# Gate matmuls on 64 rows of one head with both gates' weights, the tanh of input gates across partitions, and the norm sum one job later

## The edit

The weights of a block are stored without the zeros: rows 0 to 63 hold [recurrence | input] of the first head, rows 64 to 127 [input | recurrence] of the second, 128 columns each. A matmul takes the 64 rows of one head and gives both gates of it in one bank: of head 0 the recurrence gate on partitions 0 to 63 and the input gate on 64 to 127 of gates_0; of head 1 the other way round in gates_1. ScalarE takes the tanh in four activations of 64 partitions, of which the input gates' are read from one half of the partitions and written to the other. GpSimd's memset and SyncE's wait for it go. norm_sum(g + 1) stands behind job 6 instead of behind gate 3.

```diff
--- before.py
+++ after.py
@@ -303,7 +303,7 @@
             conv_both, hs, rope, room, hT, squares, x, k_f, kk, v_f, mask, q_raw, q_swap, q_cos, gl, qq, q8, idx, loaded, stored, keys_split, load_chunk, split_hi, split_lo, blocks,
             w_lo, job_done, own_done):
 
-    gate_w = room("gate_weights", [P, 2, LC, P])
+    gate_w = room("gate_weights", [P, LC, P])
     xpad = room("xl_behind_its_past", [P, LC, TAPS - 1 + G])
     xc = room("convolved", [P, XC, G])
     r_tanh = room("recurrence_gate", [P, G])
@@ -327,7 +327,7 @@
         gate_ps = [ctx.enter_context(nc.psum_tensor(f"gates_{n}", [P, 512], F32)) for n in range(2)]
         norm_ps = ctx.enter_context(nc.psum_tensor("norm_sums", [P, 512], F32))
 
-        consts_in, ident_in, gate_in, gate_clear = sem("constants_in"), sem("identity_in"), sem("gate_weights_in"), sem("gate_weights_cleared")
+        consts_in, ident_in, gate_in = sem("constants_in"), sem("identity_in"), sem("gate_weights_in")
         x_in = [[sem(f"x_in_{b}_{q}") for q in range(4)] for b in range(2)]
         rope_in = sem("rope_in")
         sp_a, sp_d, lam_d, lam_a = sem("softplus_dve"), sem("softplus_act"), sem("lambda_sums_ready"), sem("lambda_exp_ready")
@@ -375,10 +375,10 @@
                 for n in range(1, 3):
                     load_chunk(sp, n)
 
-                sp.wait_ge(gate_clear, 1)
                 for n in range(2):
                     for h in range(2):
-                        sp.dma_start(gate_w[h * HD:h * HD + HD, n, :, h * HD:h * HD + HD],
+                        at = (n ^ h) * HD
+                        sp.dma_start(gate_w[h * HD:h * HD + HD, :, at:at + HD],
                                      io["gate_w"][n, :, h].rearrange("c i j -> i c j")).then_inc(gate_in, 16)
                 for n in range(3, 6):
                     load_chunk(sp, n)
@@ -442,7 +442,6 @@
 
             @block.gpsimd
             def _(pool):
-                pool.memset(gate_w[:], 0.0).then_inc(gate_clear, 1)
                 pool.wait_ge(job_done, N_KEPT * LAST)
                 pool.memset(q_swap[:], 0.0).then_inc(q_set, 1)
 
@@ -494,8 +493,10 @@
                     act.wait_ge(gates_done, LC * g + c + 1)
                     wait_if_any(act, lru_done, g)
                     wait_if_any(act, decay_ready, LC * g + c)
-                    A.activation(hs[:, c], gate_ps[1][:, 0:G], ACT.Tanh, bias=half_b[:, LC + c:LC + c + 1], scale=0.5)
-                    link(A.activation(r_tanh[:], gate_ps[0][:, 0:G], ACT.Tanh, bias=half_b[:, c:c + 1], scale=0.5))
+                    for h, (own, other) in enumerate(((slice(0, HD), slice(HD, P)), (slice(HD, P), slice(0, HD)))):
+                        A.activation(hs[own, c], gate_ps[h][other, 0:G], ACT.Tanh, bias=half_b[own, LC + c:LC + c + 1], scale=0.5)
+                        ins = A.activation(r_tanh[own], gate_ps[h][own, 0:G], ACT.Tanh, bias=half_b[own, c:c + 1], scale=0.5)
+                    link(ins)
                     A.nop().then_inc(gates_used, 1)
                     A.activation(quot[:, c], r_tanh[:], ACT.Tanh, bias=half_sp[:, c:c + 1], scale=half_sp[:, c:c + 1])
                     A.activation(decay[:, c], r_tanh[:], ACT.Exp, bias=neg_half_sp[:, c:c + 1], scale=neg_half_sp[:, c:c + 1]).then_inc(decay_ready, 1)
@@ -749,8 +750,9 @@
                         pe.wait_ge(gate_in, 64)
                     pe.wait_ge(xc_ready, LC * g + c + 1)
                     wait_if_any(pe, gates_used, LC * g + c)
-                    for n in range(2):
-                        ins = T.matmul(gate_ps[n][:, 0:G], gate_w[:, n, c], xc[:, (LC * g + c) % XC], start=True, stop=True)
+                    for h in range(2):
+                        rows = slice(h * HD, h * HD + HD)
+                        ins = T.matmul(gate_ps[h][:, 0:G], gate_w[rows, c], xc[rows, (LC * g + c) % XC], start=True, stop=True)
                     ins.then_inc(gates_done, 1)
 
 
@@ -775,7 +777,7 @@
                         ins.then_inc(job_done, 1)
                         if 2 <= j < 2 + LC:
                             gate(g, j - 2)
-                        if j == 5 and g < LAST:
+                        if j == 6 and g < LAST:
                             norm_sum(g + 1)
                 for j in range(N_OWN):
                     pe.wait_ge(w_lo, N_KEPT + j + 1)
```

## The computation

```python
xc = conv_b + sum_j xpad[:, j:j+s] * conv_w[j]            # 4 taps
xb = xc.reshape(b, s, 8, 64)                              # 8 blocks of 64
r  = sigmoid(einsum('bsni,nij->bsnj', xb, lru_w_a) + lru_b_a)
ig = sigmoid(einsum('bsni,nij->bsnj', xb, lru_w_x) + lru_b_x)
log_a = -8 r softplus(-L);  a = exp(log_a)
bt = sqrt(-expm1(2 log_a)) * (ig * xc)
h[t] = a[t] h[t-1] + bt[t]
```

## Baseline

| | us |
|---|---|
| runs before | 802.44, 808.05, 825.86; median 808.05 |
| the profiled execution | 804.96 |
| its span on the slowest core (core 1) | 803.1 |
| spans of the eight cores | 786.0 to 803.1 |
| PE busy | 713.9 (89%) |
| VectorE busy | 501.9 (62%) |
| ScalarE busy | 388.1 (48%) |
| GpSimd busy | 37.0 (5%) |

### Profiler output for the unedited kernel

The page is one execution under the profiler, slowest core; times in us unless marked ns, Lnnn a source line. Parts: engine busy times, 40 slices in busy tenths (PEclk is TensorE's granted clock), DMA queues, the critical chain, the costliest instruction groups (busy, mean ns, idle before and its releaser), DMA issues. The chain is left out here.

```text
span 803.1 us, 11295 instructions; the slowest of 8 cores (786.0 to 803.1 us)
## 1 busy us (share of the span) xinstructions
PE 713.9 (89%) x4552; PEld 662.2 (82%) x4552; DVE 501.9 (62%) x720; ACT 388.1 (48%) x581; POOL 37.0 (5%) x27
## 2 busy tenths in 40 slices
PE   3989799999999999977577989897999999999991
PEld 1879798998998999976355678895999999999791
DVE  3887756955956964715574787157665656444664
ACT  5585146446436425214346567353544444544462
POOL 0000000000000000002411020002000000000200
PEclk9999999999999999989669999899999999999996
DMA  7441490180180250597920220150556565656423
GB/s 210 129 133 58 69 208 1 43 157 2 42 158 1 43 74 0 71 172 236 276 109 0 105 108 26 53 177 21 169 176 189 179 190 177 190 181 185 125 79 53
DMA packets 32932, 91.88 MB, mean 114 GB/s; under 512 B 4656, under 2 KB 14128, under 8 KB 31728
## 3 DMA queue, kind: packets, MB, share of 16 engines
q1 hardware_dynamic: 32240, 89.06, 42.5%
q0 software_dynamic: 640, 2.10, 0.9%
HBM read 79.44 MB, written 10.53 MB: 112 GB/s over the span
## 5 line engine op out<-in xcount | busy, mean ns | idle before, releaser
L252 DVE TENSOR_TENSOR weights<-weights_raw,weights 128x1024 fp32r<-128x1024 f32 x96 | 117.9, 1231 | 130.6 <-ACT weights L247 130.3
L165 PE MATMUL acc<-normed,weights_kept 128*128 128x410 f32 x960 | 190.7, 358 | 5.3 <-DVE weights_kept L252 5.3
L165 PEld LDWEIGHTS acc<-normed,weights_kept 128*128 128x128 f32 x960 | 181.8, 191 | 11.9 <-DVE weights_kept L252 6.0
L165 PEld LDWEIGHTS own_acc<-normed_own,weights 128*128 128x128 f32 x1248 | 151.2, 191 | 5.8 <-issue 3.3
L165 PE MATMUL own_acc<-normed_own,weights 128*128 128x258 f32 x1248 | 152.2, 284 | 4.1 <-POOL normed_own L1335 2.3
L247 ACT ACTIVATE weights<-weights_raw 128x1024 fp32r<-128x1024 f32 x96 | 101.3, 1057 | 89.7 <-PE own_acc L165 59.3
L165 PE MATMUL acc<-normed,weights 128*128 128x410 f32 (+1 forms) x672 | 122.4, 343 | 13.7 <-DVE weights L252 7.8
L165 PEld LDWEIGHTS acc<-normed,weights 128*128 128x128 f32 x672 | 117.6, 197 | 18.0 <-DVE weights L252 8.9
L165 PE MATMUL own_acc<-feed_forward,weights 128*128 128x258 f32 x528 | 63.4, 282 | 0.0
L165 PEld LDWEIGHTS own_acc<-feed_forward,weights 128*128 128x128 f32 x528 | 63.3, 189 | 0.0
L1002 DVE CUSTOM_DVE_ANT_0 scores<-scores_ps,mask 128x1024 f32<-128x1024 f32 x32 | 37.9, 1220 | 21.2 <-PE scores_ps L1131 21.0
(11 more groups left out here) (223 smaller groups left out, 771.1 us busy)
## 6 DMA issues: line engine op xcount, KB each, us to landing
weights_raw<-weights SPq DMA_DIRECT2D x104, 512.0 KB, 4.8
x<-x SPq DMA_DIRECT2D x20, 410.0 KB, 13.3
scratch_vT<-v_columns SPq DMA_DIRECT2D x20, 205.0 KB, 6.0
scratch_kT<-k_columns SPq DMA_DIRECT2D x5, 820.0 KB, 11.8
values_T<-scratch_vT SPq DMA_DIRECT2D x4, 1024.0 KB, 7.1
keys<-scratch_kT SPq DMA_DIRECT2D x3, 1024.0 KB, 9.1
rope_tables<-rope SPq DMA_DIRECT2D x5, 410.0 KB, 12.2
mask<-mask SPq DMA_DIRECT2D x2, 1024.0 KB, 11.9
```

Source lines behind the costliest of these rows:

```text
L165: ins = nc.tensor.matmul(out, lhs(k, a), rhs(k, b), start=first and k == 0 and i == 0, stop=last and k == n - 1 and i == 2)
L252: nc.vector.tensor_tensor(w[:, 1], raw[n % RAWS][:], w[:, 0].bitcast(F32), ALU.subtract).then_inc(w_lo, 1)
```

## Forecast, written ahead of the run

PE bounds groups 1 to 3, a chain ending in VectorE's splits group 0. Terms -2.9 (groups 1 to 3), +0.24 (group 4), -0.3 (group 0) make -3.0 us; from 806.5 to 803.5, range 796 to 811.

## Measured

The edit saved 1.2% of the run time.

| | before | after |
|---|---|---|
| runs | 802.44, 804.94, 808.05, 825.86 | 794.89, 797.08, 797.54, 799.14 |
| median | 806.5 | 797.31 |
| the profiled execution | 804.96 | 797.08 |
| span of its slowest core | 803.1 (core 1) | 795.3 (core 6) |
| spans of the eight cores | 786.0 to 803.1 | 781.4 to 795.3 |

After over before is 0.9884 [0.9855, 0.9914]: the kernel became 1.2% faster, which is the same within 2%. 797.31 lies inside the range of 796 to 811. The forecast was 803.5, a gain of 3.0 us; the medians of the table lie 806.5 - 797.3 = 9.2 us apart. In some executions of any of these kernels the cores of one die are granted a lower clock and the time grows by some per cent, as in the 825.86 of before; the ratios leave such executions out, and without it the medians are 804.94 and 797.31, 7.6 us apart (0.991, inside the interval). The interval of the ratio stands for 6.9 to 11.7 us.

What follows compares the result with a forecast made beforehand.

Steps and rivals of the forecast that it cites:

- the missing 1.2 us a group: Groups 1 to 3: group time of 61.5 us beyond PE's 60.3 of work, PE waiting before the norm sum.
- three steps of 0.343 us: Gate pair on PE: the halves' records overlap only in the middle, the last pass alone, 1.03 us.
- 0.40 for the shape: Each gate pair on PE: changing from 128 rows to 64 and back costs 0.40 us, bounds 0.2 and 0.6.
- rival A: Gate matmuls: both halves run wholly together, 1.09 us a pair, -8.4 us in all, 798.1; chance 0.15.
- Rival B: Gate matmuls: f32 halves do not overlap, 1.77 us a pair, +2.5 us in all, 809.0; chance 0.2.
- The tanh: ScalarE's four 64-partition tanh: +1.0 us a gate, with 1.2 us of cover before gate 3 in groups 1 to 3.
- its own signs: Named as showing it wrong: PE waiting for tanh before gate 3, or a group no shorter than 61.5 us.
- The norm sum: Behind job 6, groups 1 to 3: the 1.2 us wait goes, std not late; unmoved, it would grow to about 2.
- The chain: Group 0: reduction, std and VectorE's splits set job 11's start, about 88.2 instead of 91.18, 3.0 us won.
- The clock's share: Group 0: PE idles about 5 us before job 11, and the lowered clock takes 2.7 us back.
- Rival C: Group 0: PE stays at full clock, so -5.7 us in all, 800.8; chance 0.15.
- Group 4 and the small edits: Group 4: +0.24 us for gates, later tanh hidden by 1.0; memset and DMA edits between nothing and 0.2 us.

Runs made afterwards that it cites:

- norm_only: Kernel before with only the norm sum moved behind job 6: 799.47 us, ratio 0.9925 to before.
- same_rows: Kernel after with both gate matmuls on rows 0 to 63: 805.62 us in one run.
- pairs_abab: Kernel after with each gate's two matmuls issued twice, halves in turn: 805.55 us in one run.
- pairs_aabb: Kernel after with each half's matmul issued twice in succession: 807.31 and 820.57 us.
- tanh_whole: Kernel after with two tanh of 128 partitions instead of four of 64, without the crossing (head 1's gates swapped): 794.95 us, ratio 0.9855 to before.
- norm_back: Kernel after with the norm sum back behind gate 3: 809.21, 811.65, 829.33 and 833.92 us, too scattered for a ratio.
- as_changed: Kernel after, unchanged, run once more: 794.94 us, ratio 0.9882 to before.
- warm_11: Kernel after with 18 useless matmuls on PE while job 11 of group 0 waits: 792.53, 794.8, 815.36 and 839.94 us, inconclusive.

## Review

### Why the prediction was right, and why it was too small

**What bounds the kernel.** This held. Groups 1 to 3 are bound by PE, and the missing 1.2 us a group were a wait for the reduction: norm_only took it away, and the group went from 61.5 to 60.3 us, which was the sum of its work by the earlier trace rows.

**The gate matmuls: the step that failed.** The price of a pair was put together of three steps of 0.343 us and 0.40 for the shape. The 0.40 held (same_rows 6.26 for 6.28; twice the pairs in pairs_abab didn't pay it twice). It agrees with the drain that the Trainium skill names in "TensorEngine Tiling (Array Packing)", Key Properties, though no row shows what fills the 0.40 us. The three steps did not. They rested on matmuls starting one after the other in the order of the records, so that the last pass of the second half runs alone. Rows show both halves starting within 0.01 us, and two steps: 0.69 + 0.40 = 1.09. pairs_aabb shows why the assumption was wrong and not only off by a little: a half runs ahead of the other's queued matmuls whatever their order is. The terms of the forecast add up to 3.0 us and those measured to 9.2; 16 x 0.34 = 5.4 of the 6.2 between them are this. It is rival A's mechanism. That the median came within 0.8 us of rival A's 798.1 is in part luck, as the 806.5 that all these times were laid on takes in the 825.86; on the 804.9 of the others the forecast would have been 801.9 and rival A 796.5. The rows of before had it in sight: the scores' 12 matmuls in five steps are two a step, and I set that aside because they alternate. I argued an exception where the nearest row had none. Rival B, no overlap, is refuted by the same rows; what it would cost is seen in same_rows. One step of that working was also off: a 512-column matmul alone was put at 0.21 us as half an f32 record, where the fp32r matmuls of the earlier trace rows give 0.188 x 512 / 410 = 0.235. It makes the case for the overlap stronger and moves the 0.40 by 0.02.

**The tanh.** The price was mis-sized: +1.35 us a gate and not +1.0, since successive activations no longer overlap. That partitions don't make an activation cheaper held: 0.60 us for 64 where 0.59 was for 128. The cover in groups 1 to 3 was mis-sized with the pairs: gate 2's tanh end 16.6 us behind the group's start, as forecast, but PE comes to gate 3 after 16.8 us and not 17.8, so of 1.2 us of cover 0.2 were left; that no gate waited there is a narrow escape. In group 0 there was none: there the forecast took job 6 to follow gate 3 at 56.3, and PE waited 1.71 us before that gate for ScalarE, as ScalarE has a split of 1.04 us in each job there. tanh_whole takes that wait away. By its own signs the prediction was wrong at this place.

**The norm sum.** Held, with its wait and with its neighbours: no wait at its new place, std not late. The reduction ended 0.5 us later in its group and not 1.0 (128.42 - 107.85 against 129.37 - 109.29). That the wait would have grown to about 2 without the move was too low: norm_back shows 2.73 in the row, since PE came earlier by the cheaper pairs.

**Group 0.** The chain held in its parts: the reduction and splits 7, 9 and 11 ended each within 0.5 us of the forecast, and job 11 at 88.28 on core 6 where 88.2 was forecast. std was 1.6 us late by the wait before gate 3, but it did not set split 9's end by more than 0.5, as VectorE was busy nearly throughout. The clock's share was mis-sized: 2.7 us given back was core 7's full loss, laid on every core. It is nothing on some cores, 1.3 to 1.6 on others and 2.6 on three cores of as_changed, and group 0 gave 1.1 us by the medians of the cores where 0.3 was forecast. That is the remaining 0.8 of the 6.2. Rival C was thus true on three of the eight cores.

**Group 4 and the small edits.** The later tanh were hidden there, and nothing shows a cost of the missing memset or of the four DMAs; no run took them apart. What the forecast put at nothing without a reason is the stretch behind group 4: it took what is won before it to reach the end whole, and PE's waits for weights there differ by core and execution (2.2 to 9.1 us before), by nearly as much as the whole gain.

**The chances.** 0.93 for the same within 2% was right. The forecast's own 0.45 went to the wrong case; the range held because A was in it.

### What to carry to other kernels

In these kernels two matmuls on different halves of the rows overlapped wholly, f32 passes too, and it mattered little in what order they were issued; what they paid, once for a group of them, is the change of shape before and behind. Before cutting an instruction of ScalarE by partitions, count each piece at its full duration, and look for the place where the cover is thinnest, which need not be the stage where most of the instructions lie. And when an engine loses a wait, follow what it meets next: here 6 to 9 us more lay in two splits that stood behind work nobody waited for, and the 1.5 us that warm_11 won there were gone behind the next stretch that waits for weights.

### What the runs showed of the hardware

- Matmuls of 64 rows on one half of the array pass queued ones of the other half: with each half issued twice in succession both halves began within 0.02 us, and eight records took 6.28 - 4.51 - 0.40 = 1.37 us, four steps of 0.34.
- A change from 128 rows to 64 and back costs 0.40 us together at full granted clock, once for a group of matmuls, whether two or four stand in it.
- On ScalarE, tanh of 410 columns start 0.50 us apart while they stay on the same partitions, 0.59 to 0.62 when the half that is read or written changes. One of 64 partitions takes 0.60 us, one of 128 takes 0.59 to 0.61.
- After 3.0 us without a matmul, core 4's granted clock was 0.77 from 85 to 100 us (at 1.2 GHz for about half of it) and core 1's was 1.00 in the same execution. With 18 matmuls in the gap it was 1.00 on all eight cores, which came through within 0.8 us of each other.
